# Emptying the query accumulator one bank at a time, and starting the next tile on the bank that is free

### What does this kernel compute?

```python
h = rms_norm(x, norm_pre)
proj = h @ w_in                                     # (tokens, 1024) @ (1024, 4096), float32
q = proj[..., :N_GROUPS * ATTN_WIDTH].reshape(bsz, seq_len, N_GROUPS, N_HEADS, HEAD_DIM)
z = proj[..., N_GROUPS * ATTN_WIDTH:]
for g, (window, dilation) in enumerate(DILATION_GROUPS):
    o, lse = attn_fn(q[:, :, g], slopes[g], window // dilation, dilation)
    ...
o = o.reshape(bsz, seq_len, ATTN_WIDTH).astype(x.dtype) * jax.nn.silu(z)
return x + rms_norm(o @ w_out, norm_post)
```

### What does the change do?

For the 23 query tiles after the first and the first four z tiles, TensorE no longer waits for the whole accumulator. It waits for the bank with tokens 0 to 255, does the products of blocks 0 and 1 for these tokens, waits for the other bank, does the same blocks for tokens 256 to 519, and goes on with blocks 2 to 7 as before. ScalarE copies the first bank (256 prompt columns) first, then the sample columns, then the second bank's 256 prompt columns, and signals after each prompt copy. The z tiles are copied in the two cuts. The semaphore q_ready so counts two for each tile, and its other waits are doubled.

```diff
@@ -2488,7 +2488,7 @@
                 if n == 0:
                     pe.wait_ge(dn.acc_free[1], DT + 1)
                 else:
-                    pe.wait_ge(q_ready, 3 * f + 3)
+                    pe.wait_ge(q_ready, 2 * (3 * f + 3))
                     pe.wait_ge(biased, n)
                 pe.wait_ge(kr_ready, f + 1)
                 q = qT[f % 2]
@@ -2607,16 +2607,30 @@
             pe.wait_ge(nm.act_lo, 3 * DT)
             for t in range(Q0, TILES):
                 a, turn = acc_of(t)
-                pe.wait_ge(dn.acc_free[a], turn)
+                by_halves = Q0 < t < Z0 + 4
+                if not by_halves:
+                    pe.wait_ge(dn.acc_free[a], turn)
                 if t == Z0 + 4:
                     pe.wait_ge(biased, UNITS)
                 pe.wait_ge(dn.lo_ready, t + 3)
-                for k in range(8):
-                    terms = ((dn.wh, xb[0]), (dn.wh, xb[1]), (dn.wl, xb[0]))
+                terms = ((dn.wh, xb[0]), (dn.wh, xb[1]), (dn.wl, xb[0]))
+
+                def products(k, cuts):
                     for i, (w, x) in enumerate(terms):
-                        for lo, hi in CUTS:
+                        for lo, hi in cuts:
                             ins = nc.tensor.matmul(acc[a][:, 256 + lo:256 + hi], w[t % 2][:, k, :], x[:, k, lo:hi],
                                                    start=k == 0 and i == 0, stop=k == 7 and i == 2)
+                    return ins
+
+                if by_halves:
+                    moved, n = (q_ready, t - Q0) if t <= Z0 else (z_raw, t - Z0)
+                    for h in range(2):
+                        pe.wait_ge(moved, 2 * n - 1 + h)
+                        for k in range(2):
+                            products(k, CUTS[h:h + 1])
+                for k in range(8):
+                    if k >= 2 or not by_halves:
+                        ins = products(k, CUTS)
                     if k == 7:
                         ins.then_inc(dn.unit_read, 1)
                     if k not in (2, 5, 7):
@@ -2867,7 +2881,7 @@
                     if not early and slot in score_at:
                         score_keys(*score_at[slot])
                 if t == Z0 + 2:
-                    v.wait_ge(q_ready, BQ)
+                    v.wait_ge(q_ready, 2 * BQ)
                     new_scores()
                 if t == Z0 + 4:
                     v.memset(PTd[:, :, P:P + 16], 0.0)
@@ -2951,15 +2965,16 @@
                 if f >= 2:
                     act.wait_ge(s_full, 8 * (f - 1))
                 x = columns(acc[0])
+                q_out = by_residue(qT[f % 2][:, g, :])
+                q_in = x[:, 0:SEQ].rearrange("p (j r c) -> p j r c", j=2, r=4)
+                act.activation(q_out[:, 0], q_in[:, 0], ACT.Copy, scale=HD ** -0.5).then_inc(q_ready, 1)
                 if t == Q0:
                     act.wait_ge(zeroed, 1)
                 for e in range(2):
                     half = slice(HD * e, HD * e + HD)
                     act.activation(qs[half, f, :, g, e], x[half, SEQ:TOK], ACT.Copy, scale=HD ** -0.5)
-                act.activation(by_residue(qT[f % 2][:, g, :]),
-                               x[:, 0:SEQ].rearrange("p (j r c) -> p j r c", j=2, r=4), ACT.Copy,
-                               scale=HD ** -0.5).then_inc(q_ready, 1)
-                act.wait_ge(q_ready, t - Q0 + 1)
+                act.activation(q_out[:, 1], q_in[:, 1], ACT.Copy, scale=HD ** -0.5).then_inc(q_ready, 1)
+                act.wait_ge(q_ready, 2 * (t - Q0 + 1))
                 act.sem_inc(dn.acc_free[0], 1)
 
             def z_tile(t):
@@ -2968,8 +2983,10 @@
                 x, (a, turn) = columns(acc[acc_of(t)[0]]), acc_of(t)
                 func, done = (ACT.Copy, z_raw) if f < 5 else (ACT.Silu, z_ready)
                 act.wait_ge(scored, 6 * DT - 6 if f < 3 else 6 * DT)
-                act.activation(zb[:, f, :], x, func).then_inc(done, 1)
-                act.wait_ge(done, f + 1)
+                parts = CUTS if f < 4 else ((0, TOK),)
+                for lo, hi in parts:
+                    act.activation(zb[:, f, lo:hi], x[:, lo:hi], func).then_inc(done, 1)
+                act.wait_ge(done, f + 1 if f > 4 else 9 if f == 4 else 2 * f + 2)
                 act.sem_inc(dn.acc_free[a], 1)
 
             def exps(n):
```

### What does the profiler show before the change?

How to read it: one execution, slowest core, us unless ns; L and a number is a source line. 1 busy time by engine, 2 the same in 40 slices (tenths; PEclk the granted TensorE clock), 3 DMA queues, 4 the chain that set the end, 5 groups by cost and what they waited for, 6 DMA issues and landing times. The chain is left out here.

```text
span 1354.3 us, 28347 instructions
## 1 busy us (share of the span) xinstructions
PE 1263.2 (93%) x11577; PEld 1183.8 (87%) x11577; DVE 870.5 (64%) x1366; ACT 551.4 (41%) x954; POOL 492.4 (36%) x302
## 2 busy tenths in 40 slices
PE   3998888989989899999999999899999999898997
PEld 3998888989879899999999999799988888788784
DVE  5885678886859867777778313552148777575623
ACT  4233333225554334444446223433354555353541
POOL 2212210000013934244234443433367676666300
PEclk9998999999989999999999999899999999899999
DMA  9468875447826324334433352135365886675622
GB/s 206 82 114 145 145 134 124 133 152 251 302 59 181 87 86 141 113 99 141 120 92 94 95 145 59 47 94 163 97 185 158 266 266 190 232 262 160 220 91 63
DMA packets 248500, 196.22 MB, mean 145 GB/s; under 512 B 44800, under 2 KB 232088, under 8 KB 247616
## 3 DMA queue, kind: packets, MB, share of 16 engines
q1 hardware_dynamic: 247584, 161.05, 45.1%
q10 hardware_dynamic: 800, 33.53, 7.0%
HBM read 174.17 MB, written 53.87 MB: 168 GB/s over the span
## 5 line engine op out<-in xcount | busy, mean ns | idle before, releaser
L114 POOL TENSOR_TENSOR w_lo<-raw,w_hi 128x1024 fp32r<-128x1024 f32 x71 | 173.0, 2439 | 471.6 <-ACT w_hi L141 221.5
L172 PE MATMUL acc<-act_hi,w_hi 128*128 128x256 f32 (+1 forms) x816 | 169.3, 289 | 7.3 <-PEq L431 4.2
L172 PE MATMUL acc<-act_lo,w_hi 128*128 128x256 f32 (+1 forms) x816 | 166.8, 286 | 0.0
L172 PE MATMUL acc<-act_hi,w_lo 128*128 128x256 f32 (+1 forms) x816 | 166.4, 286 | 0.0
L172 PEld LDWEIGHTS acc<-act_hi,w_hi 128*128 128x128 f32 x816 | 129.0, 192 | 9.7 <-issue 6.7
L172 PEld LDWEIGHTS acc<-act_lo,w_hi 128*128 128x128 f32 x816 | 129.0, 192 | 0.0
L172 PEld LDWEIGHTS acc<-act_hi,w_lo 128*128 128x128 f32 x816 | 128.9, 191 | 0.0
L2618 PE MATMUL acc<-act_hi,w_hi 128*128 128x256 f32 (+1 forms) x512 | 111.8, 300 | 12.3 <-ACTq L2963 11.8
L109 ACT ACTIVATE w_hi<-raw 128x1024 fp32r<-128x1024 f32 x75 | 79.3, 1058 | 90.9 <-PE acc L172 55.0
L1538 POOL TENSOR_TENSOR w_lo<-raw,w_hi 128x1024 fp32r<-128x1024 f32 x28 | 73.0, 2614 | 114.8 <-ACT w_hi L1635 114.8
L2618 PE MATMUL acc<-act_hi,w_lo 128*128 128x256 f32 (+1 forms) x512 | 104.4, 286 | 0.0
(11 more groups left out here) (446 smaller groups left out, 3428.0 us busy)
## 6 DMA issues: line engine op xcount, KB each, us to landing
raw<-a_w_glu SPq DMA_DIRECT2D x64, 512.0 KB, 5.1
s_kv<-cache_kv ACTq DMA_DIRECT2D x8, 4088.0 KB, 15.7
raw<-a_w_in SPq DMA_DIRECT2D x32, 512.0 KB, 4.4
raw<-b_w_in SPq DMA_DIRECT2D x32, 512.0 KB, 4.3
q_spread<-scratch_q SPq DMA_DIRECT2D x16, 768.0 KB, 6.8
raw<-a_w_out SPq DMA_DIRECT2D x16, 512.0 KB, 3.9
raw<-w_kv SPq DMA_DIRECT2D x16, 512.0 KB, 3.8
k_rows<-cache_kv SPq DMA_DIRECT2D x32, 256.0 KB, 5.3
```

What stands on the lines that cost most here:

```text
L114: pool.tensor_tensor(self.wl[s][:, :, :], self.mem.raw[s][:, :, :], self.wh[s][:, :, :].bitcast(F32), ALU.subtract).then_inc(self.lo_ready, 1)
L172: ins = nc.tensor.matmul(mem.acc[a][:, 256 + lo:256 + hi], w[s][:, k, :], x[:, k0 + k, lo:hi], start=first and k == 0 and i == 0, stop=las ...
```

### What were the times without the change?

| | before |
|---|---|
| median of 3 runs | 1359.95 us (1355.79 to 1360.88) |
| profiled execution | 1356.13 us, span 1354.3 us |
| PE busy | 1263.2 us, 93% |
| ACT busy | 551.4 us, 41% |
| DVE busy | 870.5 us, 64% |
| POOL busy | 492.4 us, 36% |
| PE L2618, the three products of the tiles in question | 111.8 + 104.4 + 104.2 us |
| granted TensorE clock, whole span | 0.974 |

### What was expected?

The prediction took TensorE to bound the kernel between 965 and 1282 us. Stalled boundaries were to save 16 x 0.65 = 10.4 us, less 1 to 2 us for stretched transfers, leaving 9 us: 1351 us, range 1345 to 1358 us.

### Did it help?

The kernel now needs 0.58% less time.

The changed kernel takes 1350.34 us (median of 10 runs, 1342.69 to 1353.83) against 1360.41 us for the kernel before on the same chip. The ratio is 0.9942, with a 95% interval of 0.9923 to 0.9961: some 7.9 us less, worked out as 0.0058 x 1360.41. One run of the kernel before was disturbed (1762.82 us); the ratio leaves it out. A later series gave 0.9961 (0.9937 to 0.9984) for the same change.

A forecast was written before the change was run, and what follows sets the result against it.

The forecast's parts named there:

- The bound and the path: From 965 to 1282 us TensorE bounds the kernel; 15 to 16 waits, just under 1 us each, lie on the last-ending chain.
- The saving at one boundary: At a stalled tile boundary TensorE starts about 0.65 us earlier, after an estimated 0.37 us half copy; covered boundaries gain nothing.
- The failed step: Over all stalled tile boundaries from 965 to 1282 us, the saving was put at 16 x 0.65 = 10.4 us.
- The loss to the transfers: At the sample queries' two transfers on the chain, 17.38 and 12.08 us, stretching was to cost 1 to 2 us.
- The feared case: Both stalls behind sample-query transfers can grow by 5 us, more than all boundaries give; the time ends at about 1361 us.
- The time: Whole kernel: 1351 us, range 1345 to 1358 us; chance 0.62 of faster by over 0.5%, 0.05 of slower by over 0.5%.

### Why the prediction held, and where a step was off

Main cause of the gain (1350.34 us against 1360.41 us): TensorE begins each stalled tile on the bank that is already empty, and so no longer stands still for ScalarE's whole copy. With only that early start taken out of the changed kernel (TensorE waits for both banks, everything else as changed) the time went back to 1357.36 us, a ratio of 0.9996 (0.9974 to 1.0017) to the kernel before, and the matmuls waited 13.3 us for the copies again; the change has 0.9942 (0.9923 to 0.9961).

**The bound and the path: right.** The prediction said that TensorE bounds the kernel there and that 15 to 16 boundaries stall, just under 1 us each, on the chain that ended last. (Its figure fits the weight loads, 15.7 us in 16 waits; the matmuls waited 11.8 us in 15, 0.8 us each.) After the change the matmuls wait 3.3 us for ScalarE's copies in place of 11.8 us.

**The saving at one boundary: right for two kinds of boundary out of three.** It was put at 0.65 us where a boundary stalls and at nothing where scores cover it. The profile shows 0.6 us for the first boundary of a cycle of three tiles (9.2 to 8.6 us from copy to copy) and 0 for the covered one (12.0 us both times). The half copy takes 0.40 us where the prediction estimated 0.37 us. The Trainium skill ("ScalarE: Activation LUTs", section "What ACT_TABLE_LOAD costs") gives 186 ns + 0.833 ns for each column for an activation with immediate scale and bias, an estimate of 399 ns for 256 columns and 612 ns for 512. The trace agrees to 1 and 3%: medians of 403 ns, and of 631 ns for the whole copy before. The second bank was ready in time: the first six matmuls ran into the next six without a gap.

**The failed step: that all 16 stalls give the whole 0.65 us, 10.4 us in sum.** The middle boundary of each cycle gives 0.3 us. The transposes that close this tile now wait 0.56 to 0.59 us for scaled probabilities, a wait that the kernel before didn't have there. TensorE reaches them 0.6 us sooner in the cycle, thanks to the boundary ahead, and the softmax chain isn't ready for that. Each stall was counted as if ScalarE alone held TensorE back, when a second engine stood close behind. Which engine that is, the runs settle in part. GpSimd's 2.4 us weight subtraction stands right ahead of the scaling, but with half of it left out the wait stayed (0.59 us) and GpSimd itself idled 1.12 us for VectorE, which has products of cached keys ahead of the scores. So VectorE alone is late enough. In the changed kernel the two are level, though: VectorE's factor is ready at 1040.35 us and GpSimd free at 1040.42 us, so that by this trace both would have to be earlier. No run moved VectorE's work. Measured without large stalls, the stage of 32 tiles gained 8.1 us and not 10.4 us (both kernels with two cache copies cut to one row: 303.46 and 292.13 us, less a stall of 3.2 us that the first of them had).

**The loss to the transfers: right in kind, and in size for one of two traces.** The prediction took off 1 to 2 us because the chain passes twice through the sample queries' transfers (a store to DRAM and a spread load back). In two traces of the changed kernel the stage was 4.4 and 6.95 us shorter than before, so by estimate 3.7 and 1.2 us of the 8.1 us were lost there. What makes these transfers long is a cache copy of 4 MB in flight beside them: with two such copies cut to one row the longest spread load fell from 20.1 to 8.2 us, and from 21.5 to 9.8 us in the changed kernel, and the store of 12.1 us to 2.0 us. The copies were issued by the number of the tile, as before, so a faster TensorE moved both and they still met. The feared case, in which the stretched transfers eat the whole gain, did not come. Its size rested on a wrong reading: the 5 us between 17.38 and 12.08 us were taken as the spread of similar transfers, but the first is a load of 768 KB and the second a store of 12 KB. The one load differed by 1.4 us between two traces of the changed kernel. The prediction also counted a stall as its wait alone, while the granted clock behind the long ones fell to 0.50 for some microseconds.

**The time: right.** 1351 us was forecast, 9 us less than before. Measured were 1350.34 us and, by the ratio, 7.9 us less; a second series gave 0.9961, which is 5.3 us. Part of the agreement is luck: the sum over the boundaries was too high by about 2 us, the loss to the transfers differed by 2.5 us between two traces, and the interval of the ratio is 2.6 us wide to either side.

### What carries over to other kernels?

Where an accumulator spans two banks and can't be doubled, empty it bank by bank and give TensorE first the products of the free bank, as many as the other copy takes: here six matmuls (0.8 us) covered the 0.75 us of the copies left. Before the stalls are multiplied by the saving of one, ask at each kind of boundary which wait ends next: a gap for one engine can hide that another is nearly as late. Before that one is blamed, look for a third beside it: taking work from GpSimd won nothing at that boundary while VectorE was level with it. And an issue of a large copy that is tied to the tile number moves with the tiles; the speed-up doesn't separate it from the small transfer that it slows.

### What did the runs show of the hardware?

- A store of 12 KB took 1.84 to 12.46 us and a spread load of 768 KB 4.1 to 21.5 us. With two 4 MB copies beside them cut to one row, a store of 12.1 us fell to 2.0 us, and the longest load from 20.1 to 8.2 us. The same place of the same kernel gave 19.77 and 18.36 us for one load.
- Behind a wait of 3.96 us TensorE's granted clock was 0.50 for 4 us and 0.75 for the next 4 us; behind waits of up to 1.1 us it stayed at 1.00. From the end of that wait to ScalarE's next copy out of the accumulator it took 11.45 us, where 9.82 us is the rule.
- The first copy of query tile 0 began between 966.38 and 974.55 us in eight traces, though the kernels differ nowhere ahead of it. That is as much as this change brings. Two single totals can't show such a gain; tile by tile, the traces repeat to 0.1 us outside the stalls.
- GpSimd's weight subtraction has no slack: issued about one scaling later, it made TensorE wait 19.0 us for weights, and the kernel became 1% slower.
